# All of x loaded on SyncE's queue as contiguous rows, its second half behind the third resident weight slab

## What was changed

x is stored on the host as one contiguous row a partition and tile (`xa`, first half, 4,352 bytes a row; `xb`, second half, 4,864 bytes) where a tile took two pieces a partition of one array. All loads of x go to SyncE's queue. Tiles 0 to 7 are asked for at the start, 8 to 10 once the third resident slab has landed, 11 to 15 behind the loads of the attention bias. GpSimd's later slabs wait until ScalarE has used 8 of the second half's 16 blocks (`s_h` at 24). The semaphores of x are split by half.

```diff
@@ build
-    xT_d = dram("xT", [128, KC, TT])
+    xa_d = dram("xa", [8, 128, 2 * 544])
+    xb_d = dram("xb", [8, 128, 2 * XW])
...
+    def x_landed(n):
+        alike = [m for m in range(n + 1) if m % NXS == n % NXS and (m < 16) == (n < 16)]
+        return (d_xa if n < 16 else d_xb)[n % NXS], 16 * len(alike)
+
     def x_wait(e, n):
-        e.wait_ge(d_x[n % NXS], 16 * (n // NXS + 1))
+        e.wait_ge(*x_landed(n))
+
+    def x_load(e, n):
+        x_d, w = (xa_d, 544) if n < 8 else (xb_d, XW)
+        if n >= NXS:
+            e.wait_ge(s_h, 2 * (n - NXS) + 2)
+            x_wait(e, n - NXS)
+        e.dma_start(out=A(xst[n % NXS], 0, [[1, 2 * w]]), in_=x_d.ap()[n % 8, :, :]).then_inc(x_landed(n)[0], 16)
@@ block.sync
             e.dma_start(out=oht[:, :], in_=oh_d.ap()).then_inc(d_oh, 16)
+            for n in range(8):
+                x_load(e, n)
             e.wait_ge(s_ebv, 1)
             e.wait_ge(s_unit, unit[FIRST[-1]] + 1)
...
+            e.wait_ge(d_res[2], 16)
+            for n in range(8, 11):
+                x_load(e, n)
             e.wait_ge(d_bs, 16)
             for h in range(4):
...
+            for n in range(11, 16):
+                x_load(e, n)
             e.wait_ge(s_gate, 1)
@@ block.gpsimd
             ada_load(0)
-            x_load(0)
             ada_load(1)
             ada_load(2)
-            x_load(1)
             ada_load(3)
             ada_load(4)
-            x_load(2)
...
                 ada_load(2 * p)
-                x_load(p)
             ada_load(15)
             for i in range(1, NRES):
                 resident_load(i)
-            for n in range(8, 16):
-                x_load(n)
+            e.wait_ge(s_h, 24)
             for what, n in loads:
@@ make_h
-                e.activation(out=hT[:, kc, lo:lo + w], in_=xst[n % NXS][:, kc % 2, 0:w], func=AF.Identity,
+                e.activation(out=hT[:, kc, lo:lo + w], in_=A(xst[n % NXS], (kc % 2) * w, [[1, w]]), func=AF.Identity,
```

More of the change, by code:

```diff
@@ L580, in build @@
         d_res = [sem("d_res%d" % i) for i in range(NRES)]
-        d_x = [sem("d_x%d" % i) for i in range(NXS)]
+        d_xa = [sem("d_xa%d" % i) for i in range(NXS)]
+        d_xb = [sem("d_xb%d" % i) for i in range(NXS)]
         d_wb = [sem("d_wb%d" % i) for i in range(NWB)]
@@ L649, in ada_load @@
                 e.dma_start(out=A(wb[j % NWB], 0, [[1, KC * 256]]), in_=chunk(wada_d, j)).then_inc(d_wb[j % NWB], 16)
[L651 to L658, removed]
             def resident_load(i):
@@ L1522, in make_in_maps @@
         m = dict(shared)
-        m.update(xT=xT, xs=np.ascontiguousarray(x2[s0:s0 + T]), cpack=cpi)
+        xa = np.ascontiguousarray(xT[:, :, 608:].reshape(128, 8, 2 * 544).transpose(1, 0, 2))
+        xb = np.ascontiguousarray(xT[:, :, :XW].reshape(128, 8, 2 * XW).transpose(1, 0, 2))
+        m.update(xa=xa, xb=xb, xs=np.ascontiguousarray(x2[s0:s0 + T]), cpack=cpi)
         maps.append(m)
```

## The program it belongs to

```python
mod = (silu(c) @ w_ada + b_ada)[:, None, :]
shift, scale, gate = split(mod, 3)              # 3 x 2048
h = x * (1.0 + scale) + shift                   # x: 8192 x 2048 float32
proj = h @ w_in
q, k, v, g_attn, glu_a, glu_b, g_conv = split(proj, SPLIT_POINTS)
y_attn = banded_sink_attention(q, k, v, rel_bias, sinks) * silu(g_attn)
y_conv = conformer_conv(glu_a, glu_b, ...) * silu(g_conv)   # GLU, width-31 conv, LayerNorm, SiLU, 1024x1024
y = concatenate([y_attn, y_conv]) @ w_out
return layer_norm(ALPHA * x + gate * y, ln_g, ln_b)
```

## The kernel as it stood

| what | value |
|---|---|
| profiled execution: time, span of the slowest core | 667.56 us, 666.0 us |
| cores | 660.4 to 666.0 us |
| PE busy | 531.5 us (80%) |
| DVE busy | 477.2 us (72%) |
| ACT busy | 310.7 us (47%) |
| chain that ended last | PE 59%, DMA 21%, issue 8%, ACT 5%, DVE 5% |
| `xst<-xT`, 544 KB: number, median from asking to landing | 8, 21.6 us |
| `xst<-xT`, 608 KB | 8, 35.9 us |
| `wres<-wslabs` | 2, 31.1 us |

### Profiler output for the unedited kernel

One profiled execution on the slowest core, in us unless ns is written; L12 is line 12 of the kernel. 1 busy time (PEld: TensorE's weight loads), 2 busy tenths in 40 slices (PEclk: granted clock), 3 DMA queues, 4 the chain that ended last, 5 costly groups with the idle time before them and its releaser, 6 DMA issues.

```text
span 666.0 us, 11574 instructions; the slowest of 8 cores (660.4 to 666.0 us)
## 1 busy us (share of the span) xinstructions
PE 531.5 (80%) x3698; PEld 268.8 (40%) x3752; DVE 477.2 (72%) x811; ACT 310.7 (47%) x694; POOL 53.2 (8%) x94
## 2 busy tenths in 40 slices
PE   1111101579999999999999999999998999999992
PEld 1111101234544447644455554544443444444441
DVE  1000000059999989999999899999999658948886
ACT  1111111118312158652999997999959216102211
POOL 2211113001000000000000000000021000000000
PEclk9999999969999989999999999999998999999998
DMA  8999999998944584334525987357549982171523
GB/s 137 178 183 183 181 185 186 183 252 211 164 81 89 79 147 93 65 61 77 111 49 95 155 155 128 64 93 117 110 65 155 161 287 93 64 252 64 197 120 126
DMA packets 19195, 89.84 MB, mean 135 GB/s; under 512 B 2208, under 2 KB 2368, under 8 KB 12352
## 3 DMA queue, kind: packets, MB, share of 16 engines
q0 software_dynamic: 13440, 75.54, 60.3%
q1 hardware_dynamic: 5696, 13.57, 6.1%
HBM read 139.06 MB, written 8.79 MB: 222 GB/s over the span
## 4 chain that ended last, share of the span: by engine, by line
PE 59%; DMA 21%; issue 8%; ACT 5%; DVE 5%; DVEq 0%; SPq 0%; POOL 0%; ACTq 0%; POOLq 0%
PE psf L749 35%; PE psf L934 17%; DMA wb<-wada 13%; DMA wres<-wslabs 4%; DVE vT L1265 3%; DMA wb<-wslabs 2%; PE psf L800 2%; DMA oht<-onehot 2%; PE psf L866 1%; PE psf L906 1%; ACT P L1058 1%; PE psf L854 1%; ACT Pb L1068 1%; ACT L1058 1%; PE psf L878 1%
## 5 line engine op out<-in xcount | busy, mean ns | idle before, releaser
L749 PE MATMUL psf<-hT,wb 128*128 128x512 bf16 (+1 forms) x1309 | 259.3, 351 | 5.0 <-ACT sgcT L1011 1.2
L1265 DVE SCALAR_TENSOR_TENSOR vT<-uT,cpk,vT 128x512 f32<-128x512 f32 x300 | 206.6, 745 | 3.1 <-ACT vT L1033 1.0
L749 PEld LDWEIGHTS psf<-hT,wb 128*128 128x128 bf16 x1344 | 115.0, 98 | 132.9 <-issue 6.8
L749 PE MATMUL psf<-chl,wb 128*128 128x2 bf16 x768 | 23.4, 164 | 96.3 <-DMA wb<-wada 96.3
L1170 DVE COPY mtmp<-psf 128x2 f32<-128x2 f32 x16 | 2.6, 160 | 118.8 <-PE psf L749 118.8
L969 ACT ACTIVATE hT<-xst,modT,s1T 128x544 bf16<-128x544 f32 (+1 forms) x32 | 26.3, 861 | 107.7 <-DVE s1T L1175 63.7
L749 PEld LDWEIGHTS psf<-chl,wb 128*128 128x128 bf16 x768 | 22.2, 101 | 100.3 <-issue 99.1
L934 PE MATMUL psf<-woutb,yTa 128*128 128x512 bf16 x251 | 60.5, 379 | 0.6 <-DVE sgcT L1326 0.3
L934 PE MATMUL psf<-woutb,sgcT 128*128 128x512 bf16 x251 | 60.7, 379 | 0.3
L1058 ACT ACTIVATE P<-psf,nm 128x161 f32<-128x161 f32 x128 | 48.6, 395 | 4.8 <-DVE nm L1273 4.2
L1068 ACT ACTIVATE Pb<-P,rden 128x160 bf16<-128x160 f32 x128 | 44.1, 421 | 1.1 <-PE psf L866 1.0
(11 more groups left out here) (147 smaller groups left out, 641.4 us busy)
## 6 DMA issues: line engine op xcount, KB each, us to landing
wb<-wada POOLq DMA_DIRECT2D x24, 1024.0 KB, 19.3
wb<-wslabs POOLq DMA_DIRECT2D x19, 1024.0 KB, 11.6
woutb<-wout POOLq DMA_DIRECT2D x16, 512.0 KB, 15.8
vT<-xs SPq DMA_DIRECT2D x7, 1024.0 KB, 11.1
out<-vT POOLq DMA_DIRECT2D x6, 1024.0 KB, 4.7
xst<-xT POOLq DMA_DIRECT2D x8, 608.0 KB, 35.9
xst<-xT POOLq DMA_DIRECT2D x8, 544.0 KB, 21.6
wres<-wslabs POOLq DMA_DIRECT2D x2, 1024.0 KB, 31.1
```

The costliest lines, as they stand in the source:

```text
L749: ins = e.matmul(out, lhsT=l, rhs=r, start=(i == 0), stop=(i == len(pairs) - 1))
L1265: e.scalar_tensor_tensor(out=acc[:, lo:lo + n], in0=ub[:, 2 + j + lo:2 + j + lo + n], scalar=cpk[:, C_CW + r * 31 + j:C_CW + r * 31 + j + ...
```

## A guess before measuring

Transfers were taken to bind the kernel up to about 137 us, TensorE being nearly always busy behind that. Cheaper x tiles (4.4 us) plus an earlier start (0.5) minus a burst stall (1) gave 4 us gained: 665 us, range 659 to 671.

## On the chip

Run time stayed within half a per cent, down by 0.38%.

The changed kernel takes 666.32 us (median of 20 runs) against 668.79 us for the kernel before (20 runs): ratio 0.9962, 95% interval 0.9952 to 0.9973. It is 2.5 us faster. (Now and then the cores of one die run at a lower clock and either kernel takes much longer, 703.01 us in one of the 20 runs; the ratios leave such runs out.) The profiled execution took 665.35 us, its slowest core 663.8 us.

What follows compares the result with a forecast made beforehand.

Steps and rivals of the forecast that it cites:

- The modulation stage is bound by transfers: Up to about 137 us transfers bind the kernel (share 1.01 between 16 and 98 us); the stage's gain should reach the end.
- A tile of x becomes cheaper by 0.55 us: In the modulation stage, a first-half tile in 4,352-byte rows takes about 2.05 us: 0.55 us less, 4.4 us over eight.
- a fixed price of about 69 ns for each piece: For slab and x transfers, a fit: about 69 ns fixed plus 0.043 ns a byte for each row.
- Asking for x at the start: At the kernel's start, loads asked at 3 us may fill some of the first slices, gaining another 0.5 us.
- The second half of x, asked for only when the third resident slab is there: Behind the third resident slab: about 2 us of empty queue, last tiles late, TensorE's burst stalls about 1 us.
- The sum: Over the whole kernel: 4.4 us from cheaper tiles plus 0.5 at the start minus 1 in the burst, 4 us gained.
- The way to a slower kernel: Bytes, not rows, set x's price; late second half at 2.6 us a tile stalls the burst 4 us: 673 us; slower 0.22.

## Looking back

### Why the prediction was right on the layout and too large in its sum

The main cause of the gain is the new layout of x, one long row a partition and tile, and not the queue. With the layout changed and nothing else changed, the kernel took 661.53 us against 664.85 us (ratio 0.9955, 0.9939 to 0.9970); the whole change has 0.9962 (0.9952 to 0.9973) on one chip and 0.9949 (0.9924 to 0.9974) on the other. I forecast 4 us, to 665 us; measured were 2.5 us, 666.32 us against 668.79 us. The range of 659 to 671 us held it.

**The modulation stage is bound by transfers, and what it gains reaches the end.** Right in the main: 3.1 of 4.4 us did. The kernel's first 130 us wait for one modulation slab after another. On the mean of the eight cores, the mean core below, the last of these products came 4.4 us earlier (134.09 to 129.71 us) and the mean of the core spans fell by 3.1 us.

**A tile of x becomes cheaper by 0.55 us, 4.4 us over eight tiles, because its 256 short pieces become 128 long ones.** Right in size on the mean core. From the ninth of the 16 modulation products to the last, 8 slabs and 4 tiles took 59.97 us there before; after, 8 slabs alone took 50.56 us, so a slab costs 6.32 us and a tile cost (59.97 - 50.56) / 4 = 2.35 us, not the 2.6 us that I had read from the slowest core. The drop is 4.38 / 8 = 0.55 us. The durations of the packets (the unit in which the profile counts the DMA engines' work) give the same: with the layout alone changed, those of the first half on GpSimd's queue took 202 instead of 272 ns in the mean, 0.56 us for a tile's 8 on each engine (the two traces are from two chips, on which the slabs' packets took 783 and 788 ns).

**The reason given for it, a fixed price of about 69 ns for each piece.** Not borne out. The median packet on GpSimd's queue took 168 ns with either layout, and that queue sent 13,440 packets with either; what went away were slow packets (nine tenths within 566 ns before, within 256 ns with long rows). A fixed price would also have saved 0.55 us on each tile of the second half, and on the same chip and queue those packets went only from 261 to 242 ns, 0.15 us a tile. That the size came out right for the first half is thus in part luck. What made the packets slow is open: with the number of pieces the change also made a tile one block, where its partitions lay 73,728 bytes apart, moved the place at which the first half's pieces start, and no run separates these. On SyncE's queue, where each piece is a packet, a second piece costs 21 ns at the median (two packets of 101 ns against one of 181 ns). The same change of layout on SyncE's queue, with the second half where it had been, is worth 3.1 us of the stage (130.12 to 127.0 us), 0.39 us a tile, and 664.34 to 661.45 us in time. (The kernel with long rows has them in the second half too, but that lies behind the stage.) The Trainium skill, "DMA: Bandwidth & Descriptors", section "Specifications", gives 512 bytes as the least transfer for full rate. Pieces of 2,176 bytes are well over that. The median packet agrees (168 ns for two pieces or one row on GpSimd's queue), the mean does not (272 against 202 ns), so here the measurement decides against reading it as a promise that longer rows gain nothing.

**Asking for x at the start fills idle time of the DMA engines there, 0.5 us.** Wrong, it was nothing. The engines' share in the first 16 us went from 0.86 to 0.85, and the first modulation product moved from 14.01 to 14.08 us on the mean core. The queue as such is a small matter once the rows are long: with long rows, the last modulation product comes at 127.18 us with all of x on GpSimd's queue and at 127.0 to 127.2 us with the first half on SyncE's, and the kernels take 661.53 and 661.06 us. This is the Trainium skill's rule in the same page, section "Issuing engines are not separate DMA queues": all queues run on the same 16 engines. With short pieces, moving the first half alone to SyncE's queue and asking for it at the start gave 1.3 us (ratio 0.9984, 0.9973 to 0.9994), for which I have no shown cause.

**The second half of x, asked for only when the third resident slab is there, costs about 1 us in the burst.** Right in the stage. (The estimate kept two times of the kernel before, the third resident slab near 146 us and the burst at 156.71 us. On the slowest core both came some 3 us earlier, at 142.8 and 153.78 us, so the difference between them stood.) The transfers stood nearly still from 142 to 145 us (share 0.02), and from the burst to the attention bias the mean core took 23.86 us against 22.94 us; on the other chip it was 23.84 against 22.94 us with the second half put back. In time that was only 0.25 us there (661.70 against 661.45 us), not resolved, and the mean span shows nothing of it (656.7 us against 656.9 and 657.5 us with the second half put back).

**The sum, 4.4 + 0.5 - 1 = 4 us.** This is the step that was too large. On the mean core 4.4 us at the last modulation product became 3.9 us at the second resident slab, which now started 6.4 us after that product instead of 6.0 (not explained, and no larger than the differences among the later runs), 3.0 us behind the burst, and 2.5 us in the metric, which takes the slowest core. I had added 0.5 us for the start, which never came, and had set nothing aside for the rest.

**The way to a slower kernel** was a burst that stalls 4 us behind late tiles, for 673 us, if long rows did not pay. With the old layout on SyncE's queue and the late second half the kernel took 671.81 us (ratio 1.0097, 1.0076 to 1.0119), and the mean core lost 5.4 us in the burst (28.38 against 22.94 us). So the danger was real, and the long rows are what keeps the late second half harmless: with short pieces, moving the second half too and asking for it late costs 7.5 us (671.81 against 664.34 us with the first half alone moved), with long rows 0.25 us.

### What to carry to other kernels

Where transfers bind a stage, look at how the tensors lie in memory, in long rows or in pieces, before the choice of queue or the order: storing a tensor so that each partition of a tile is one row gave the entire gain here, with no instruction moved. A price for each piece that is fitted to two kinds of transfer is not a mechanism: the durations of the packets showed that it was not one here. Read stage marks on all cores and not on the slowest alone; a per-tile price from one core was off by a tenth. And when a load that feeds a stage is deferred until it must share the engines with bulk weights, give it few long rows, as a tile in short pieces loses far more beside them.

### What the runs showed of the hardware that I had not expected

- The two queues cut the same short pieces into different packets. With the old layout a tile makes 144 packets on GpSimd's queue and 272 on SyncE's ((7,872 - 5,696) / 8); with long rows it makes 144 on both.
- A tile made of short packets fares badly beside slabs. On the mean core of one chip the last packet of x ended 7.6 us after the first of the later slabs was asked for, where long rows needed 5.0 us. On the slowest core TensorE stood still for 5.12 us before the last two blocks.
- Packets of one size, on one queue, differ in a long tail and not at the median. With 4,352 bytes in two pieces or in one row, the median is 168 ns; the mean is 272 or 202 ns. On SyncE's queue, where each piece is a packet, two pieces take 202 ns at the median against 181 ns for the row, and 280 against 220 ns in the mean.
- The second half of x gained much less from long rows than the first: its packets went from 261 to 242 ns in the mean, both at a median of 187 ns. Its old pieces of 2,432 bytes started at the beginning of a feature block's row, those of the first half in its middle, and they came behind the slabs and not between them; which of these matters is not shown.
